# Gated delta rule, block inverse: joins and couplings on 64 or 96 stationary columns or rows

## What was changed

Join 0 no longer writes the last 32 rows of `inv`, join 1 writes only the off-diagonal blocks that it adds, and the couplings after them read only the rows that are kept. In `joined`, join 0's first product has 96 stationary columns in place of 128; join 1's first product has 64 stationary columns and 32 moving ones in place of 128 and 128; join 1's second has 96 stationary columns in place of 128. In `coupled`, the products of n = 1 and n = 2 contract over 96 and 64 rows in place of 128. In `join`, n = 1 subtracts only the off-diagonal 32x32 blocks, in place: one instruction of 32 partitions for `inv` and two for `invT`, in place of two of 128 partitions.

```diff
+        QUARTER = P // 4
+        PAIRS = [(slice(2 * b * QUARTER, (2 * b + 1) * QUARTER), slice((2 * b + 1) * QUARTER, (2 * b + 2) * QUARTER),
+                  slice(b * QUARTER, (b + 1) * QUARTER)) for b in range(2)]
+        kept_rows = slice(0, 3 * QUARTER)
...
             def join(h, n):
...
-                    was, wasT = (inv, invT) if n else (first, firstT)
-                    dve.tensor_tensor(inv[:, part, :], was[:, part, :], x[:, 0], ALU.subtract)
-                    dve.tensor_tensor(invT[:, part, :], wasT[:, part, :], x[:, 1], ALU.subtract).then_inc(s_t, 1)
+                    if n:
+                        up, down, _ = PAIRS[0]
+                        dve.tensor_tensor(inv[down, part, up], inv[down, part, up], x[down, 0, :, up], ALU.subtract)
+                        for up, down, packed in PAIRS:
+                            last = dve.tensor_tensor(invT[up, part, down], invT[up, part, down],
+                                                     x[up, 1, :, down], ALU.subtract)
+                        last.then_inc(s_t, 1)
+                        continue
+                    dve.tensor_tensor(inv[kept_rows, part, :], first[kept_rows, part, :], x[kept_rows, 0],
+                                      ALU.subtract)
+                    dve.tensor_tensor(invT[:, part, :], firstT[:, part, :], x[:, 1], ALU.subtract).then_inc(s_t, 1)
...
             def coupled(h, n):
...
                         if n == J - 1:
-                            last = pe.matmul(out[:, low], cT[:, c, :], x[:, c, low], start=True, stop=True)
+                            last = pe.matmul(out[:, low], cT[low, c, :], x[low, c, low], start=True, stop=True)
+                        elif n:
+                            last = pe.matmul(out, cT[kept_rows, c, :], x[kept_rows, c, :], start=True, stop=True)
                         else:
-                            last = pe.matmul(out, (cT if n else near_cT)[:, c, :], x[:, c, :], start=True, stop=True)
+                            last = pe.matmul(out, near_cT[:, c, :], x[:, c, :], start=True, stop=True)
...
             def joined(h, n):
...
-                        pe.matmul(pt[:, at:at + P], xT[:, i, :], m1[:, i, :], start=True, stop=True)
+                        if n:
+                            pe.matmul(pt[low, at:at + QUARTER], xT[:, i, low], m1[:, i, 0:QUARTER],
+                                      start=True, stop=True)
+                            last = pe.matmul(pt[kept_rows, at + HALF:at + HALF + P], m1[:, i, kept_rows], xT[:, i, :],
+                                             start=True, stop=True)
+                            continue
+                        pe.matmul(pt[kept_rows, at:at + P], xT[:, i, kept_rows], m1[:, i, :], start=True, stop=True)
                         last = pe.matmul(pt[:, at + HALF:at + HALF + P], m1[:, i, :], xT[:, i, :],
                                          start=True, stop=True)
```

## The computation

```python
a = jnp.where(strict, jnp.einsum('bhnid,bhnjd->bhnij', kb, k) * decay, 0.0)
eye = jnp.eye(c, dtype=q.dtype)
rhs = jnp.concatenate([v * beta[..., None], kb * jnp.exp(gc)[..., None]], axis=-1)
sol = lax.linalg.triangular_solve(a + eye, rhs, left_side=True, lower=True)
u, w = sol[..., :dv], sol[..., dv:]
```

## Where the time went without the edit

| | us |
|---|---|
| median of 3 runs (lowest 2659.54) | 2663.14 |
| the profiled execution's own time | 2661.84 |
| its span | 2660.1 |
| TensorE matmuls busy | 2594.3 (98%) |
| TensorE weight loads busy (they overlap matmuls) | 2153.7 (81%) |
| VectorE busy | 1637.7 (62%) |
| ScalarE busy | 1116.7 (42%) |
| GpSimd busy | 1180.7 (44%) |

### Its profile

The page is one execution under the profiler, slowest core; times in us unless marked ns, Lnnn a source line. Parts: engine busy times, 40 slices in busy tenths (PEclk is TensorE's granted clock), DMA queues, the critical chain, the costliest instruction groups (busy, mean ns, idle before and its releaser), DMA issues. The chain is left out here.

```text
span 2660.1 us, 34055 instructions
## 1 busy us (share of the span) xinstructions
PE 2594.3 (98%) x12821; PEld 2153.7 (81%) x12821; DVE 1637.7 (62%) x1743; ACT 1116.7 (42%) x1648; POOL 1180.7 (44%) x721
## 2 busy tenths in 40 slices
PE   7899999999999999999999999999999999999998
PEld 5788888888878888888888788888878888888887
DVE  5677666676177666665455657557557666665454
ACT  6445545545353443433344334434533434343242
POOL 2444333435313878774443111112413887874442
PEclk9999999999999999999999999999999999999999
DMA  3111011102342222224554111012521222224453
GB/s 121 30 43 47 32 41 46 47 32 73 95 146 78 87 72 96 72 95 159 180 173 137 58 32 48 24 55 70 166 98 64 87 84 84 80 99 155 171 189 115
DMA packets 84540, 238.06 MB, mean 89 GB/s; under 512 B 8928, under 2 KB 22816, under 8 KB 84416
## 3 DMA queue, kind: packets, MB, share of 16 engines
q1 hardware_dynamic: 84416, 236.39, 26.8%
HBM read 189.66 MB, written 46.69 MB: 89 GB/s over the span
## 5 line engine op out<-in xcount | busy, mean ns | idle before, releaser
L398 POOL TENSOR_TENSOR f_wlo<-f_raw,f_whi 128x512 fp32r<-128x512 f32 (+1 forms) x210 | 427.6, 2037 | 490.1 <-ACT f_whi L439 490.1
L712 DVE TENSOR_TENSOR f_hlo<-f_hraw,f_hhi 128x512 fp32r<-128x512 f32 x88 | 182.9, 2084 | 198.9 <-ACT f_hhi L497 198.9
L439 ACT ACTIVATE f_whi<-f_raw 128x512 fp32r<-128x512 f32 (+1 forms) x210 | 172.0, 834 | 269.2 <-PE f_value L82 252.2
L398 POOL TENSOR_TENSOR f_wlo<-f_sums,f_whi 128x512 fp32r<-128x512 f32 x144 | 188.5, 1319 | 39.8 <-ACT f_whi L439 39.8
L439 ACT ACTIVATE f_whi<-f_sums 128x512 fp32r<-128x512 f32 x144 | 90.4, 627 | 271.2 <-POOL f_sums L404 271.2
L80 PE MATMUL f_value<-x_hi,f_whi 128*128 128x512 f32 x416 | 162.7, 391 | 1.2 <-POOL f_wlo L398 1.2
L81 PE MATMUL f_value<-x_lo,f_whi 128*128 128x512 f32 x416 | 162.6, 391 | 0.0
L82 PE MATMUL f_value<-x_hi,f_wlo 128*128 128x512 f32 x416 | 162.5, 391 | 0.0
L80 PE MATMUL f_part<-f_whi,f_hhi 128*128 128x512 f32 x352 | 137.9, 392 | 0.0
L82 PE MATMUL f_part<-f_whi,f_hlo 128*128 128x512 f32 x352 | 137.5, 391 | 0.0
L81 PE MATMUL f_part<-f_wlo,f_hhi 128*128 128x512 f32 x352 | 137.1, 389 | 0.0
(11 more groups left out here) (539 smaller groups left out, 7649.0 us busy)
## 6 DMA issues: line engine op xcount, KB each, us to landing
f_raw<-in_ffn_w_up SPq DMA_DIRECT2D x88, 512.0 KB, 3.6
f_raw<-in_ffn_w_down SPq DMA_DIRECT2D x88, 512.0 KB, 3.6
hidden<-f_hid SPq DMA_DIRECT2D x44, 512.0 KB, 2.7
f_hraw<-hidden SPq DMA_DIRECT2D x88, 256.0 KB, 4.0
g_raw_first<-in_gdn_w_in SPq DMA_DIRECT2D x16, 512.0 KB, 3.6
g_raw<-in_gdn_w_in SPq DMA_DIRECT2D x16, 512.0 KB, 4.2
f_xt<-x_mid SPq DMA_DIRECT2D x16, 512.0 KB, 4.8
l_raw_first<-in_gla_w_in SPq DMA_DIRECT2D x12, 512.0 KB, 3.5
```

The source lines that it names most:

```text
L398: pool.tensor_tensor(part_of(w_lo, k), source, part_of(w_hi, k).bitcast(F32), ALU.subtract) \
L439: act.activation(part_of(w_hi, k), source, ACT.Copy).then_inc(s_hi, 1)
L712: dve.tensor_tensor(h_lo[d % FFN_SLOTS][:, :], h_raw[d % HIDDEN_RAWS][:, :], plain32(h_hi[d % FFN_SLOTS][:, :]), ALU.subtract).then_inc(s_ ...
```

## Timing with the edit

New time over old: 1.0052, so slower.

| | before | after |
|---|---|---|
| median, us | 2660.22 | 2674.84 |
| range, us (without one outlying run of before, 8724.83) | 2659.54 to 2663.14 | 2670.71 to 2679.55 |
| profiled execution, its span, us | 2661.84, 2660.1 | 2675.60, 2673.9 |
| TensorE matmuls busy, us | 2594.3 | 2612.1 |
| VectorE busy, us | 1637.7 | 1627.0 |

The ratio is 1.0052, with a 95% interval of 1.0038 to 1.0066: the kernel became 14.6 us slower, where 10 us faster was forecast. VectorE does 10.7 us less; TensorE is busy 17.8 us more.

What follows compares the result with a forecast made beforehand. TensorE was taken to bound the delta rule's heads; 6.9 us from join 1's first product, 1 from the 96-column products and 2 from the wait, some 10 off 2663, gave 2653 us, 2643 to 2662 in 8 of 10 cases.

Steps and rivals of the forecast that it cites:

- TensorE bounds the heads: Delta rule's heads: TensorE's slices stand at nine tenths with short waits around the joins, so each changed product's TensorE cost counts.
- The load of the stationary columns sets the pace, so 64 columns save half, 6.9 us: Join 1's first product, 64 stationary and 32 moving columns: 128 records save 0.05 us each, 6.9 us.
- The rival: Join 1's alternating 64- and 96-column loads: 128 switches at 0.08 us cost 10 us, giving 2664 us; no chance stated.
- The 128 moving columns hold the 96-column products near 0.11 us a record, count 1 us: Two products with 96 stationary columns: 128 moving columns hold them near 0.11 us a record; 1 us counted, not 7.2.
- Fewer rows in the couplings: nothing: Couplings reading fewer rows keep their stationary columns, so they save nothing.
- VectorE's smaller subtractions take away the 2.2 us wait: Join 1's subtractions take half the time or less; most of TensorE's 2.2 us wait at the last coupling goes.

## Review

### Why the prediction was wrong

The change was to make TensorE's products in the block inverse narrower; 2653 us was forecast, and it went from 2660.2 to 2674.8 us.

**The main cause.** Join 1 issues its two products of a chunk in turn, and the change made one 64 stationary columns wide and the other 96. Going from 64 columns to a wider load, or back, TensorE no longer hides most of the load under the product ahead: in the trace the load begins 0.23 and 0.38 us after the start of the product ahead, where it used to begin 0.11 us after. A pair takes 0.62 us where the two full products took 0.45: 0.17 us on each of 64 pairs, 11 us. With the same products merely reordered, four of 64 and then four of 96, eight pairs took 3.2 us where they take 5.0 alternating and 3.6 before the change, and the kernel took 2657.3 us. With join 1's two products put back to full width and all the rest of the change kept, it took 2661.4 us, no more than the kernel before beside it (2661.3). With 128 in place of 96 beside the 64 it stayed slow (0.66 us a pair, 2675.9 us); with 128 stationary and 32 moving columns beside the 96 a pair took 0.41 us. The Trainium skill, TensorEngine Tiling (Array Packing), section Key Properties, says that changing the tiling mode drains TensorE. Its section Available Configurations lists 64 columns as a mode of its own beside the full 128. If a product of 64 columns runs in that mode, which no trace shows directly, the timings agree: 96 and 128 alternate free of cost in join 0 (0.44 us a pair), 64 and 96 or 128 do not.

The rest of the change gives some 3 us of the 11 back, 0.4 us a head: from one head to the next it is 78.2 us before, 79.2 with the whole change, and 77.8 with join 1's two products put back to full width. So the change costs 8 us net, apart from the clock.

**The second cause, 4 to 5 us of the median.** In the first head no projection runs between the steps, and TensorE pauses for 1.1 and 1.5 us around join 1's coupling. Before the change full products followed and the clock stayed at full speed. With the narrow ones the granted clock fell to 0.50, the 1.2 GHz level, one pair after the second pause and stayed there for some 17 us. The changed kernel's two executions with a mean clock of 0.995 took 2670.7 us, and the other four, at 0.990 to 0.994, 2674.4 to 2679.6. With the first head alone put back to full products the clock was 1.00 there, and the kernel took 2668.2 us, 6.6 less than the changed one; 1.4 of that is the head's eight pairs at 0.17. The fall goes with the narrow products and not with the alternation: it appears as well in the traces with the grouped order and with 32 moving columns under a full load; with 128 in place of 96 beside the 64 it came some 6 us later, at about 109 us, in the coupling of join 2. By the mean clocks, not every execution has it. Of 30 executions of the four kernels with narrow products in the first head 15 had a mean clock of 0.992 or less, of 36 of the kernel before none, and of 17 of the two with full products there one. With 128 stationary and 32 moving columns the seven slower of ten (0.989 to 0.992) took 8.5 us more than the three others, by their medians. That the low stretch in the first head is what lowers these means is seen in one profiled execution of each kernel, and argued for the rest. The two causes together, 8 and 4 to 5 us, make 12 to 13 of the 14.6; the rest is not attributed.

**Point by point.**

- "TensorE bounds the heads": right. 0.17 us more per pair is 1.4 us a head, and a head became 1.0 us longer, with 0.4 saved elsewhere in it.
- "The load of the stationary columns sets the pace, so 64 columns save half, 6.9 us": right within a run of equal widths. In the grouped order four such products take 0.58 us with one change of width, where four full ones took 0.89. It failed in the kernel as changed, because that pace had been read from join 2, where sixteen loads of 64 follow one another, and was applied to a product with wide ones on both sides. This is the step that failed.
- The rival, that each change of width costs 0.08 us, named the mechanism, but undersized it. It was charged 128 times, 10 us, against savings of 10 us and so came out even, at 2664. Against the rates of uniform runs (0.12 and 0.22 us a product) a pair lost 0.28 us over its two changes, 0.14 us each. The 0.08 had been read where 512-column products surround the change once; the many changes in a row deserved more than a rival's place.
- "The 128 moving columns hold the 96-column products near 0.11 us a record, count 1 us": right in kind, 0.44 us a pair in join 0 in place of 0.45, some 0.4 us in all.
- "Fewer rows in the couplings: nothing": right. The coupling of n = 2 over 64 rows kept its sixteen loads at 1.86 us, 0.11 each, as the eight in 0.97 us were over 128 rows. The Trainium skill, TensorE: Matmul & The Clock Gate, section LDWEIGHTS (loading the stationary operand), says that a load's time goes by its columns and not by the contraction rows. By that rule the couplings cost what they did before, and the trace agrees.
- "VectorE's smaller subtractions take away the 2.2 us wait": right. The wait is gone, and with join 1's products put back and all the rest changed a head took 77.8 us in place of 78.2, some 3 us over eight heads, where the smaller subtractions and the 96 columns had been put at 3 together. The kernel's median did not show it, 2661.4 us beside 2661.3, as its mean clock was lower (median 0.994 beside 0.995); at a mean clock of 0.995 it took 2658.0 and 2658.1 us where the kernel before took 2661.2 to 2662.8.
- The clock was not thought of at all. The forecast priced work taken away from TensorE only by its time, and 4 to 5 us of the median came from this.

What stays open: how many of the first head's eight chunks would need full products to hold the clock, and why the clock fell later, at 124 us, in the trace with join 1's products put back, where the kernel before kept it.

### What to carry to other kernels

Before narrowing one of two products that alternate, look at what stands beside it: products of 64 stationary columns pay off in runs of their own, and cost more than they save when each stands between wider ones. Read a rate from a stretch with the same neighbours as the place where it will be used, and sort products by width where the data allow it. Where TensorE comes out of a pause, lighter products can cost more than their own time, so look at the granted clock there after any change that thins out its work, and compare executions of like clock before calling a small saving absent.

### What the runs showed of the hardware

- A change between 64 stationary columns and 96 cost about 0.14 us on average in float32 (a pair of 0.62 us where uniform runs give 0.12 and 0.22), and 128 in place of 96 made it no cheaper (0.66 us a pair); between 96 and 128 nothing could be seen (0.44 us a pair, as for two of 128).
- A float32 product of 128 stationary and 32 moving columns beside one of 96 and 128 took 0.14 us, and the pair 0.41, less than the 0.45 of two full ones: a short moving operand beside a full load did no harm, a load of 64 columns beside a wider one did.
- TensorE's clock fell to 0.50 in a stretch where it counts as busy throughout, after pauses of only 1.1 and 1.5 us, in the profiled executions of the kernels with narrow products in the first head (that of 64 beside 128 among them, 0.52 from 110 to 116 us). With full products after the same pauses it stayed at 1.00 from 98 to 122 us in three traces; in one of the three it fell to half at 124 us, after a later pause of 2.27 us.
